# A projection block of a hybrid layer: 128 full-width matmul instructions, or two units of seven quarter products

## What was changed

Block 4 becomes units 6 and 7 in place of `rkv_block(4)`. The sums x1 and x2, which lay where the gate is later written, move or are made again: x1 lies beside the weight sums, and x2 and x4 are made a second time for the two units. VectorE makes the sums and adds of unit 6 before the key norms of pair 0, and those of unit 7 behind the decay sums of pair 0. The third quarter of block 5's weights is loaded into memory that the attention's q, k, v outputs take later.

```diff
-        UNITS_R, PER, X_SUMS = 6, 7, 4
+        x2_late, x4_late = (area(attn_area + j * 8 * P, 8, P)[0] for j in range(2))
+        third_quarter = area(attn_area + 2 * 8 * P, KQ, CW)[0]
+        UNITS_R, UNITS_K, PER, X_SUMS = 8, 6, 7, 4
...
+            sp.wait_ge(u_p, PER * (UNITS_R - 1))
+            load_last_block(0)
+            load_last_block(1)
+            sp.wait_ge(u_T, X_SUMS + 4 * (UNITS_R - 1) + 1)
+            sp.wait_ge(u_p, PER * (UNITS_R - 1) + 2)
+            load_last_block(2)
+            sp.wait_ge(u_p, PER * UNITS_R)
+            load_last_block(3)
             for t in range(TT):
                 sp.dma_start(res[:, t, :], x[0, t * P:(t + 1) * P, :]).then_inc(s_x[t], 16)
-            load_rkv(RB - 1)
...
                     n = PER * u + i
+                    if outs and i < 4:
+                        pe.wait_ge(s_l3, 2 * MT + MT // 2 + n % 4 + 1)
...
                 product(1, w12, xquarter(1, 0))
+                if outs:
+                    key_sums()
...
-            rkv_block(4, outs=True)
+            rkv_unit(6, outs=True)
+            rkv_unit(7)
+            pe.sem_inc(s_free, 16)
+            pe.sem_inc(s_pr, 12)
...
                 for i in range(4):
                     act.wait_ge(s_l2, 12 * half + (MT + i + 1))
                     a.copy(gate[:, 4 * half + i, :], ps[:, 4 * (1 - half) + i, 0:S]).then_inc(s_l3, 1)
+            rkv_spread(6)
...
             act.sem_inc(r_yw, 1)
+            rkv_spread(7)
             exps(0)
             state_scales(0)
             act.wait_ge(r_prep, 1)
             exps(1)
             state_scales(1)
-            rkv_copies(4)
             last_block_copy(0)
...
             rkv_sums(4)
             mix_block(2)
+            dve.wait_ge(s_l1, 4)
+            v.tensor_tensor(x2_late, xquarter(1, 1), x1, ALU.subtract).then_inc(u_S, 1)
+            dve.wait_ge(u_S, 1)
+            v.tensor_tensor(x4_late, xquarter(1, 0), x2_late, ALU.subtract).then_inc(u_S, 1)
             rkv_sums(5)
             mix_block(3)
...
             dve.sem_inc(r_yv, 1)
+            rkv_sums(6)
             key_norms(0)
             unit_keys(0)
             decay_sums(0, first=True)
+            rkv_sums(7)
             plain_factors(0, 0)
             decayed_factors(0, 0, first=True)
             key_norms(1)
```

More of the change, by code:

```diff
@@ L168, in hybrid_layer @@
         lamrow, q = work(q, 4, 64)
-        x1, x2 = (gate.rearrange("p a b -> p (a b)")[:, j * 8 * P:(j + 1) * 8 * P].rearrange("p (k s) -> p k s", k=8)
-                  for j in range(2))
+        x2 = gate[:, 0:4, :].rearrange("p a b -> p (a b)").rearrange("p (k s) -> p k s", k=8)
         x3 = area(attn_area + KT * (64 + 64 + 160), 8, P)[0]
@@ L174, in hybrid_layer @@
         wsums = res.rearrange("p t d -> p (t d)")
-        w1, w2, w4 = (wsums[:, j * 8 * P:(j + 1) * 8 * P].rearrange("p (k n) -> p k n", k=8) for j in range(3))
-        UNITS_R, PER, X_SUMS = 6, 7, 4
+        w1, w2, w4, x1 = (wsums[:, j * 8 * P:(j + 1) * 8 * P].rearrange("p (k n) -> p k n", k=8) for j in range(4))
+        x2_late, x4_late = (area(attn_area + j * 8 * P, 8, P)[0] for j in range(2))
+        third_quarter = area(attn_area + 2 * 8 * P, KQ, CW)[0]
+        UNITS_R, UNITS_K, PER, X_SUMS = 8, 6, 7, 4
         DONE_R, ADDED_R, SUMS_R = PER * UNITS_R, (PER - 1) * UNITS_R, X_SUMS + 4 * UNITS_R
@@ L618, in _, with load_last_block @@
                                      s_ring[2 * (u % 2) + j], 16)
[L619 to L622, removed]
+            def load_last_block(kq):
+                dst = third_quarter if kq == 2 else eslot[kq].rearrange("p (k n) -> p k n", k=KQ)
+                sp.dma_start(dst, w_in_t[:, kq * KQ:(kq + 1) * KQ, RW0 + 5 * CW:RW0 + 6 * CW]).then_inc(s_ring[kq], 16)
+            sp.wait_ge(u_p, PER * (UNITS_R - 1))
[6 more added lines that the diff above has]
+            load_last_block(3)
             for t in range(TT):
                 sp.dma_start(res[:, t, :], x[0, t * P:(t + 1) * P, :]).then_inc(s_x[t], 16)
-            load_rkv(RB - 1)
             with sp.Fori(0, MT) as p:
@@ L901, in key_sums, with rkv_block @@
                         last.then_inc(s_nrm, 1)
-            def rkv_block(n, outs=False):
+            def rkv_block(n):
                 for kq in range(4):
@@ L915, in rkv_block @@
                             pe.wait_ge(s_xTa, 4)
-                        if kq == 0 and outs:
-                            pe.wait_ge(s_l3, 2 * MT + MT // 2 + c + 1)
                         for k in range(KQ):
@@ L923, in rkv_block, with rkv_unit @@
                     last.then_inc(s_free, 1)
-                    if outs and kq == 0:
-                        key_sums()
-            def rkv_unit(u, fold=False):
+            def rkv_unit(u, fold=False, outs=False):
                 w11, w12, w21, w22 = wquarters(u)
@@ L958, in rkv_unit @@
                 pe.wait_ge(u_T, X_SUMS + 4 * u + 2)
-                product(3, w2, x2)
+                if u >= UNITS_K:
+                    pe.wait_ge(u_S, 2)
+                product(3, w2, x2 if u < UNITS_K else x2_late)
                 pe.wait_ge(u_T, X_SUMS + 4 * u + 3)
@@ L963, in rkv_unit @@
                 product(5, w21, x3)
-                product(6, w22, x4)
+                product(6, w22, x4 if u < UNITS_K else x4_late)
             rkv_block(0)
@@ L988, in _ @@
             rkv_unit(5)
-            pe.sem_inc(s_free, 12)
-            pe.sem_inc(s_pr, 9)
             pe.wait_ge(s_lora2, 16 * 7)
@@ L998, in _ @@
                     elif i >= 4:
-                        pe.wait_ge(u_r, ADDED_R - (i == 4))
+                        pe.wait_ge(u_r, (PER - 1) * UNITS_K - (i == 4))
                     rows = (slice(0, 64), slice(64, 128))[j]
@@ L1173, in _ @@
                         pe.wait_ge(s_prA, 4 * RB + c - 1)
-                wv = eslot[kq].rearrange("p (k n) -> p k n", k=KQ)
+                wv = third_quarter if kq == 2 else eslot[kq].rearrange("p (k n) -> p k n", k=KQ)
                 for k in range(KQ):
@@ L1359, in unit @@
                 pe.wait_ge(u_T, SUMS_R + 4 * j + 1)
-                pe.wait_ge(u_S, 1)
+                pe.wait_ge(u_S, 3)
                 product(j, UP5, S1, T1)
                 pe.wait_ge(u_T, SUMS_R + 4 * j + 2)
-                pe.wait_ge(u_S, 2)
+                pe.wait_ge(u_S, 4)
                 product(j, UP6, S2, T2)
@@ L1366, in unit @@
                     logits(2 * j - 1)
-                pe.wait_ge(u_S, 3)
+                pe.wait_ge(u_S, 5)
                 product(j, UP3, S4, b22)
                 pe.wait_ge(u_T, SUMS_R + 4 * j + 3)
-                pe.wait_ge(u_S, 4)
+                pe.wait_ge(u_S, 6)
                 product(j, UP7, S3, t3)
@@ L2516, in _ @@
             v.tensor_tensor(S1, quarter(1, 0), quarter(1, 1), ALU.add).then_inc(u_S, 1)
-            dve.wait_ge(u_S, 1)
+            dve.wait_ge(u_S, 3)
             v.tensor_tensor(S2, S1, quarter(0, 0), ALU.subtract).then_inc(u_S, 1)
             weight_sum(0, 2)
-            dve.wait_ge(u_S, 2)
+            dve.wait_ge(u_S, 4)
             v.tensor_tensor(S4, quarter(0, 1), S2, ALU.subtract).then_inc(u_S, 1)
```

## What the kernel has to compute

```python
xn = rms_norm(h, g_mix[l])                       # 256 tokens x 2048
proj = xn @ w_in[l]
dq, dk, dv, rr, rk, rv = jnp.split(proj, split_at, axis=-1)     # each 256 x 1024
...
# in rwkv7_time_mix:
r = r + (token_shift(r) - r) * mu_rkv[0]
k = k + (token_shift(k) - k) * mu_rkv[1]
v = v + (token_shift(v) - v) * mu_rkv[2]
...
kk = k_h * k_k
kk = kk / jnp.maximum(jnp.linalg.norm(kk, axis=-1, keepdims=True), 1e-12)
k_h = k_h * (1.0 + (a_h - 1.0) * k_a)
# then a scan over the tokens with a 64 x 64 state for each of 16 heads
```

## Baseline

| | |
|---|---|
| median of 3 runs | 1549.91 us (1548.58 to 1550.03) |
| the profiled execution | 1549.41 us, span 1547.4 us |
| TensorE matmul busy | 1275.4 us, 82% of the span |
| VectorE busy | 553.9 us, 36% |
| ScalarE busy | 326.3 us, 21% |
| mean DMA rate | 311 GB/s; 430 GB/s from about 630 us on |
| the chain that ended last | PE 52%, DMA 46% |

### One profiled run, no edit

How to read it: one execution, slowest core, us unless ns; L and a number is a source line. 1 busy time by engine, 2 the same in 40 slices (tenths; PEclk the granted TensorE clock), 3 DMA queues, 4 the chain that set the end, 5 groups by cost and what they waited for, 6 DMA issues and landing times.

```text
span 1547.4 us, 23531 instructions
## 1 busy us (share of the span) xinstructions
PE 1275.4 (82%) x9830; PEld 744.1 (48%) x9830; DVE 553.9 (36%) x1226; ACT 326.3 (21%) x749; POOL 49.8 (3%) x101
## 2 busy tenths in 40 slices
PE   7999999999999999977757666757767767766776
PEld 6998888888886569522212212222222222222233
DVE  8565646777644676521111111120111111111213
ACT  2113122444332444311111111111111111110112
POOL 3000000001110000000000000000000000000001
PEclk9999999999999999998888888887897897987988
DMA  9534222223334258899999999999999999999996
GB/s 301 178 109 177 96 83 83 84 83 103 104 104 156 90 218 346 360 432 431 431 430 431 430 433 434 433 430 432 432 429 432 434 433 430 432 432 430 431 432 272
DMA packets 71107, 481.26 MB, mean 311 GB/s; under 512 B 9437, under 2 KB 41078, under 8 KB 57974
## 3 DMA queue, kind: packets, MB, share of 16 engines
q1 hardware_dynamic: 70274, 479.96, 76.2%
q10 hardware_dynamic: 756, 0.19, 0.1%
HBM read 478.04 MB, written 2.10 MB: 310 GB/s over the span
## 4 chain that ended last, share of the span: by engine, by line
PE 52%; DMA 46%; ACT 1%; issue 1%; DVE 1%; ACTq 0%; SPq 0%
DMA ring<-in_moe_w_gate_dram 20%; DMA ring<-in_moe_w_up_dram 15%; PE ps L1147 12%; DMA ring<-in_moe_w_down_dram 10%; PE ps L1427 7%; PE ps L944 5%; PE ps L919 4%; PE ps L1232 4%; PE ps L1344 3%; PE ps L1446 2%; PE ps L1033 2%; PE ps L1176 2%; PE ps L1021 1%; PE ps L1454 1%; PE ps L1402 1%
## 5 line engine op out<-in xcount | busy, mean ns | idle before, releaser
L1427 PE MATMUL ps<-ring,oT 128*32 128x512 f32 x2016 | 331.8, 819 | 231.8 <-DMA ring<-in_moe_w_gate_dram 147.9
L1427 PEld LDWEIGHTS ps<-ring,oT 128*32 128x32 f32 x2016 | 81.1, 144 | 477.7 <-issue 334.0
L2607 DVE TENSOR_TENSOR oT<-oT,ps 128x128 f32<-128x128 f32 x31 | 8.9, 287 | 538.5 <-ACT oT L1920 538.5
L1147 PE MATMUL ps<-xT,ring 128*128 128x256 f32 x768 | 185.1, 388 | 0.0
L1147 PEld LDWEIGHTS ps<-xT,ring 128*128 128x128 f32 x768 | 140.3, 190 | 20.6
L1446 PE MATMUL ps<-ring,oT 128*32 128x512 f32 x992 | 116.2, 610 | 12.2 <-DMA ring<-in_moe_w_down_dram 7.6
L1906 ACT COPY oT<-ps 128x512 f32<-128x512 f32 x32 | 18.7, 585 | 285.8 <-PE ps L1427 285.8
L1911 ACT COPY oT<-ps 128x512 f32<-128x512 f32 x32 | 18.7, 585 | 275.4 <-PE ps L1427 275.4
L1446 PEld LDWEIGHTS ps<-ring,oT 128*32 128x32 f32 x992 | 31.9, 111 | 75.7 <-issue 58.0
L1438 PEld LDWEIGHTS ps<-fold,oT 128*128 128x128 f32 x496 | 57.7, 192 | 19.3 <-issue 19.3
L2624 DVE TENSOR_TENSOR res<-res,ps 128x512 f32<-128x512 f32 x56 | 38.6, 689 | 78.2 <-PE ps L1454 78.2
(11 more groups left out here) (414 smaller groups left out, 1623.0 us busy)
## 6 DMA issues: line engine op xcount, KB each, us to landing
ring<-in_moe_w_gate_dram SPq DMA_DIRECT2D x32, 4096.0 KB, 34.1
ring<-in_moe_w_up_dram SPq DMA_DIRECT2D x31, 4096.0 KB, 32.8
ring<-in_moe_w_down_dram SPq DMA_DIRECT2D x30, 4096.0 KB, 32.6
ring<-in_w_in_dram SPq DMA_DIRECT2D x24, 1024.0 KB, 7.5
ring<-in_w_in_dram SPq DMA_DIRECT2D x32, 768.0 KB, 4.9
ring<-in_w_out_dram SPq DMA_DIRECT2D x16, 1024.0 KB, 5.4
ring<-in_moe_w_down_dram SPq DMA_DIRECT2D x6, 1024.0 KB, 12.2
res<-in_x_dram SPq DMA_DIRECT2D x4, 1024.0 KB, 8.7
```

What stands on the lines that cost most here:

```text
L1147: last = mm(ps[:, 6 + (par + c) % 2, 0:S], wv[:, k, c * P:(c + 1) * P], xT[:, kq * KQ + k, :], start=(kq == 0 and k == 0), stop=(kq == 3 a ...
L1427: last = mm(ps[c * B:(c + 1) * B, 1 + j, :], xe[:, par, k, :], w[k], start=(kq == 0), stop=(kq == 3), tile_position=(0, c * B))
```

## A guess before measuring

TensorE was taken to set the time up to the expert stage; the bonus about 8.2 us later plus 1.4 us for a slower clock, with nothing behind taking it up, gave 1559.5 us, range 1555.5 to 1563.0.

## Measured

New time over old: 1.0072, so slower.

The changed kernel takes 1560.35 us, the median of 4 runs (1558.5 to 1560.96); the kernel before, with a fourth run, 1549.28 us. It is slower by 11.1 us: the ratio is 1.0072, with a 95% interval of 1.006 to 1.0084.

What follows compares the result with a forecast made beforehand.

Steps and rivals of the forecast that it cites:

- TensorE's saving: Block 4 as two units: 2.4 us less matmul time, some 0.5 us lost at the start, ending near 173.9, not 175.80.
- VectorE's order: Preparation behind unit 7's last add, near 174.4: mask products end near 193.0, TensorE reaches the bonus about 8.2 us later.
- No slack behind: Behind the bonus matmul nothing was waiting for anybody else, so its delay of about 8.2 us stays to the end.
- The clock: Behind TensorE's new wait at the bonus: a slower granted clock may cost 0 to 3 us more, say 1.4.
- The case for the other side: VectorE's preparation stays hidden, mask products in time: 1547.5 us; chances: faster by over 0.2% 0.06, within 0.2% 0.05.

## Review

### Why the prediction of a slower kernel was right

The change makes block 4 out of two units of seven quarter products, and the kernel became 11.1 us slower (1560.35 against 1549.28 us; forecast 1559.5 us, which was 9.6 above the 1549.91 us then on record). The main cause: the units' adds bind VectorE until TensorE has ended the last product, so the preparation of the first head pairs, which VectorE used to make under the plain block, now comes behind it, the mask products of the first pair end at 193.0 us, and TensorE waits 9.8 us for them at its next step, the bonus matmul.

- **TensorE's saving is real and small.** The forecast: 2.4 us less of products, about 0.5 us of it lost at the start, units done near 173.9. From the first product (145.14) to the last (173.85) the units took 28.71 us, the plain block from 144.48 to 175.80 took 31.32, both with 3.45 us of key sums in between: 2.6 us saved. The start came 0.66 us later, 0.54 of it in the idle time ahead of the first product (1.04 us for 0.50), so the units were done 1.95 us earlier than the block, at 173.85.
- **VectorE's order is what costs.** The forecast put the mask products at 193.0 us, from the last add near 174.4 plus 12.45 us of factors, norms, decay sums and keys, 3.0 of mix, 2.85 of mask products and 0.3 between them. They ended at 192.99: the last add at 174.24, the stretch from 174.40 to 186.83 (12.43 us), the mix 3.0, the mask products 2.85. The bonus moved from 184.80 to 193.05, 8.25 us; forecast 8.2.
- **No slack behind.** The forecast said that nothing later would take the delay up. The first inverse came 11.04 us late and the expert stage 11.03 us late; the median moved by 11.07.
- **The clock was the term that was mis-sized.** The forecast allowed 0 to 3 us for a slower clock behind the wait, 1.4 as the likeliest. The granted clock fell to 0.50 during the wait, that is 1.2 instead of 2.4 GHz, and stayed there for the first matmuls behind it: the bonus took 1.22 us for 0.43, the next 16 instructions 5.45 us for 3.45, together 2.79 us longer. The sum 8.25 + 2.79 = 11.04 is the whole delay. With TensorE kept busy by 21 spare matmuls in the wait the clock stayed at 1.00, the bonus took 0.70 us and those 16 took 3.45, and the kernel took 1557.63 us. So 2.5 of the 2.8 us are the clock; 0.27 us of the bonus stayed at full clock, and their cause is open. The Trainium skill ("TensorE: Matmul & The Clock Gate", Part 1, on the clock gate) says that the gate passes all or half of the clock by how busy the engine has lately been. The trace agrees: 0.50 in the idle wait, 1.00 with the spare matmuls in it.
- **What the forecast could have read.** As the ground for its price it named a clock of 0.67, the mean of 10 us behind a wait for weights in the expert stage of the kernel before; how 1.4 us came of it, it does not say. That mean mixes two levels, as the same stretch shows when it is cut smaller (each engine's busy time, then PEclk):

```profile
694.67:699.50 4.83, 4.83 (x24) 1.31 (x28) 0.00 (x0) 0.00 (x0) 0.00 (x0) 0.50 0.99 424
...
700.00:700.50 0.50, 0.50 (x11) 0.00 (x0) 0.00 (x0) 0.00 (x0) 0.00 (x0) 1.00 1.28 524
```

  TensorE, back from a wait of 6.1 us, worked at 0.50 for some 5.3 us and then at 1.00. Half of 5.3 is 2.7 us, an estimate from these rows, and close to what the new wait cost.
- **The time was hit closer than the sum.** The forecast rise was 9.6 us and the measured one 11.07; the 1.5 us between them are about the 1.4 by which the clock was priced too low. That the time itself was only 0.85 us off is luck: with its fourth run the median of the kernel before came out 0.63 us lower.
- **Proof from both sides.** With the same units and the same VectorE operations, only put in another order (as one copy of ScalarE was) so that the preparation fills the pauses between the adds, the kernel took 1546.99 us, 1.8 us faster than the kernel before measured with it, 1548.82 (ratio 0.9987, 0.9977 to 0.9996). With the plain block kept and only VectorE's preparation put behind it, the kernel took 1560.93 us, 12.1 us slower than before. So neither the seven products nor the transfers are at fault.
- **The other half of the change does not show.** With the third quarter of block 5's weights loaded late into its old slot the changed kernel took 1559.92 us, no different within the spread of the runs: TensorE then waited 9.4 us instead of 9.8 for VectorE. What that early load is worth where the wait is gone was not tried.

The case for the other side, that the preparation would stay hidden and only the saved matmul time be left at 1547.5 us, is what the reordered kernel showed, but it needs an order of VectorE's work that the change did not have. Its 1546.99 us lie 1.8 us below the kernel before, where that sum had 2.4 and left the later start out; that the times agree to 0.5 us is again owed in part to the lower median of the kernel before.

### What to carry to other kernels

When a product is bought with fewer matmuls and more adds, price the adds by where they stand in the other engine's order, not by whether its busy share has room: VectorE was 37% busy over the span, and still TensorE waited 9.8 us for it. An engine that works through one fixed list passes the time of the last event it waits for on to everything behind; so lay work that does not depend on that event ahead of the wait, in the pauses of the chain, and leave behind it only what truly needs it. And count a wait of TensorE of this length with the slower matmuls behind it, here 1.7 to 2.8 us on top of 9.4 to 9.8 us. Read that price from a stretch that holds only the work behind a wait: a mean over a longer one hides how low the clock was and for how long.

### What the runs showed of the hardware

What TensorE lost behind nearly equal waits was not one number: behind 9.8 us the bonus and the next 16 instructions were 2.8 us longer in the changed kernel and 1.7 us in the kernel whose preparation alone came late, and behind 9.4 us, with the third quarter loaded late, 2.2 us (the 16 instructions took 5.45, 4.40 and 4.90 us). The low clock was the same, but it lasted differently long after the work began again. The windows are of the changed kernel, then of the one with late preparation, then of the one with the late load; each begins with the bonus.

```profile
193.05:198.00 4.95, 4.95 (x12) 3.96 (x13) 2.47 (x4) 0.00 (x0) 2.51 (x3) 0.50 0.01 3
...
198.20:198.40 0.20, 0.20 (x2) 0.17 (x2) 0.00 (x0) 0.00 (x0) 0.00 (x0) 1.00 0.00 0
```

```profile
194.21:197.00 2.79, 2.79 (x7) 2.23 (x8) 2.48 (x4) 0.00 (x0) 1.68 (x3) 0.50 0.00 0
...
197.20:197.40 0.20, 0.20 (x2) 0.17 (x2) 0.00 (x0) 0.00 (x0) 0.20 (x1) 0.96 0.00 0
```

```profile
192.56:196.00 3.44, 3.44 (x8) 2.81 (x9) 2.47 (x4) 0.00 (x0) 2.34 (x3) 0.50 0.00 0
...
196.60:196.80 0.20, 0.20 (x3) 0.17 (x2) 0.00 (x0) 0.00 (x0) 0.00 (x0) 1.00 0.00 0
```

TensorE worked at 0.50 for about 5.1, 3.0 and 4.0 us. Half of that, 2.5, 1.5 and 2.0 us, with the 0.27 us that the bonus kept at the full clock, is an estimate that meets the 2.8, 1.7 and 2.2 us to within 0.1. What sets how long it lasts is not shown here, so a forecast from one wait should carry a range of about that width.
